# Attention and convolution stage of a fused encoder layer: operands in PSUM, softmax by half units, sums grouped on GpSimd

## Chip, cores and metric

The kernel runs on all 8 cores of one Trainium2 chip, one program for all. Each core has its own slice of the sequence. The metric is device microseconds of the slowest core; lower is better.

## What is computed

One layer of a streaming encoder. What matters here is the part between the input projection and the output projection:

```
proj = x @ w_in                                   # q, k, v, and the two halves a, gate of the conv input
q, k = partial_rotary(q), partial_rotary(k)
attn = softmax(q k^T / 8 with a sink per head, window of 2 chunks) v
c_in = a * sigmoid(gate)
c    = silu(layer_norm(depthwise_conv31(c_in)))
h    = layer_norm(ALPHA * x + concat(attn, c) @ w_out)
# behind it: up projection, ConvFFN, down projection, gated per-layer embedding, layer norm
```

## The kernel before

Activations lie transposed: 128 features by tokens. Each core takes 256 prompt tokens with a halo, plus a few sample tokens. Every matmul is in split fp32: weights and inputs are cut into a high part (cast to fp32r, on ScalarE) and a low part (raw minus high), and three products are summed (`multiply`, L472 to L474).

**Weight panels.** Weights come as panels of 128x1024 in one order. For each panel SyncE's queue issues a transfer into `w_raw` (3 slots), ScalarE casts it to `w_hi` (L780), GpSimd subtracts to get `w_lo` (L430; 6 slots), and TensorE multiplies. The transfer of panel n waits until `w_lo` of panel n-3 is made. Panels 0 to 13 are gate and a of the four conv blocks, then k, v, q0 to q3. Panels 14 to 16 and 20 are the attention half of the output projection, 17 to 19 and 21 the conv half.

**Order by hand.** Each engine has one program whose calls are written out in order, with semaphores between engines. `SUMS_BEHIND` and `PRODUCTS_BEHIND` say behind which panel GpSimd and ScalarE do how many steps of conv block 1: ScalarE makes 31 products from PSUM (L770), GpSimd adds them up (L456, L462). Conv blocks 0 and 2 are done on VectorE, 31 taps each (L1056, input in PSUM, accumulator in SBUF). Block 3 is split: 22 taps on TensorE as matmuls with diagonal matrices (L499), 9 on VectorE (`late_taps`, L1080 to L1089) from `g_pe`, a copy in SBUF.

**Attention.** `rotate` (L1100 to L1106): shuffle of the projection, product with cos and product of the shuffled tile with sin, sum. Three units: 0 and 1 of 128 rows and 8 heads, 2 of 64 rows and 2 heads. For each unit: scores on TensorE (L544), `maxima` on VectorE (L1119 to L1128), exponentials on ScalarE (L831), `divide` on VectorE (L1134 to L1139), transposes on TensorE (L553), copy on ScalarE (L840), mix with the values on TensorE (L565), copy to `att_raw` (L850), then cast to `mix_hi` (L934) and `att_lo` (L1314). Beside that lie `sample_conv` (L1169 to L1182) and the sum of block 3 (L1095). When `cnv_raw` of all blocks is there, TensorE forms its mean (L693); then the output projection of the attention half starts (L472, from `mix_hi`), and the layer norm of the conv goes on beside it: centring (L1320), squares (L943), variance (L700), root (L947), reciprocal (L1187), silu (L953), `state_taps` (L1157) and `p_lo` (L1323) on VectorE in between.

Of the kernel before, what the change touches and what calls it, by code (L numbers as in the profile page):

```python
# [5 lines left out]
F32 = mybir.dt.float32  # L6
# [6 lines left out]
P = 128  # L13
# [95 lines left out]
CONV_BANK = 6  # L109
# [5 lines left out]
UNIT_BANKS = (slice(2, 4), slice(0, 2), slice(4, 6))  # L115
# [6 lines left out]
TAPS_BEFORE = (9, 10, 2, 1)  # L122
# [9 lines left out]
LATE = (4, 4, 1, 0)  # L132
# [10 lines left out]
PRODUCTS_BEHIND = {8: 2, 9: 2, 10: 2, 11: 2, 12: 2, 13: 2, 14: 2, 15: 6, 16: 6, 17: 5}  # L143
SUMS_BEHIND = {7: 1, 8: 1, 9: 1, 10: 1, 11: 1, 12: 1, 13: 1, 14: 8, 15: 8, 16: 8}
assert sum(PRODUCTS_BEHIND.values()) == sum(SUMS_BEHIND.values()) == CONV_K
TAP_RING = 14
PIECES = [slice(k, k + 2) for k in range(0, KB, 2)]
# [44 lines left out]
def build(nc, I, O):  # L192
# [3 lines left out]
    def place(name, cols, dt=F32, offset=None):  # L196
# [22 lines left out]
    assert PE_TAPS * P <= 2 * KB * QW  # L219

    mix_hi = place("mix_hi", [KB, QW], F32R)
    att_base = at[0]
    att_lo = place("att_lo", [HB, QW], F32R)
    att_raw = place("att_raw", [HB, QW], F32, offset=att_base)
# [54 lines left out]
    smx, smax, snm, ssk, ssum, sesk, sden, sinv = (  # L279
        place(name, [UNITS, N_HEADS]) for name in ("smx", "smax", "snm", "ssk", "ssum", "sesk", "sden", "sinv"))  # L280
# [6 lines left out]
    def prm(name, k=0, n=1):  # L287
# [16 lines left out]
                         "turn_done", "probt_done", "o_done", "att_done"))  # L304
    att_hi_done, att_lo_done, cnv_hi_done, cnv_lo_done, z_done, h_hi_done, h_ready, masked = (
# [36 lines left out]
    def head_cols(u, h):  # L342

        n = unit_heads(u) // N_KV
        return range(8)[UNIT_BANKS[u]][h // n], slice(h % n * P, h % n * P + P)

    with nc.Block() as block:
# [70 lines left out]
        def _(pool):  # L418
# [48 lines left out]
        def _(pe):  # L467
# [25 lines left out]
            def conv_taps(count):  # L493

                for k in range(conv_at[0], conv_at[0] + count):
                    if k == 0:
                        pe.wait_ge(diag_done, 3)
                        pe.wait_ge(glu_done, PE_BLOCK + 1)
# [49 lines left out]
            def turn(u):  # L548
                rows = unit_rows(u)
                pe.wait_ge(prob_done, u + 1)  # L550
                for h in range(unit_heads(u)):
# [4 lines left out]
            def mixed(u):  # L556
                bank = range(8)[UNIT_BANKS[u]][0]
                pe.wait_ge(probt_done, u + 1)
                if u == 0:
                    pe.wait_ge(vtok_done, len(V_ROUNDS))  # L560
                for kv in range(N_KV):
                    r, hs = slice(HD * kv, HD * kv + HD), slice(HB * kv, HB * kv + HB)
# [10 lines left out]

            def out_half(e):
                kind, m = e
                panel, out = weights(e), ps[:, bank_of(e), 0:QW]
                if kind == "att":
                    pe.wait_ge(att_lo_done, 2)
# [81 lines left out]
            pe.wait_ge(x_lo_done, len(PIECES) + 1)  # L660
# [18 lines left out]
            turn(0)  # L679
# [885 lines left out]
```

## Time and profile before

| | us |
|---|---|
| median of 3 runs | 396.58 |
| the three runs | 375.46, 396.58, 400.29 |
| profiled execution, its own time | 373.28 |
| its span, core 3 (slowest) | 371.3 |
| spans of the eight cores | 365.8 to 371.3 |
| busy: PE, VectorE, ScalarE, GpSimd | 334.0, 236.5, 206.0, 266.4 |

The time of an execution is the span of its slowest core and about 2 us around it. Busy shares are means over stages with different limits: from 145 us on TensorE is nearly always busy, between 60 and 100 us it is not.

### The profile page before, as it was taken

Reading aid. Unit: us, or ns where it says so; the run is one execution under the profiler, and the core shown is the slowest. Engines: PE = TensorE matmul, PEld = TensorE weight load, DVE = VectorE, ACT = ScalarE, POOL = GpSimd, SP = SyncE. Lnnn points to the kernel's source line nnn. Section 1 sums busy time; section 2 is a strip of 40 time slices with the busy share of each in tenths; the row PEclk is TensorE's granted clock in tenths of the full one; section 3 lists DMA queues with packets and bytes.
Section 4 is the critical chain, followed back from the end, with each engine's and each line's share of the span. In section 5 each row is a group of like instructions: output and inputs, shape, how many; then the busy total and the mean of one; then the engine's idle time right before and its main releaser. Section 6 shows DMA issues by size and latency. Waiting matters only on the chain.

```text
span 371.3 us, 6589 instructions; the slowest of 8 cores (365.8 to 371.3 us)
## 1 busy us (share of the span) xinstructions
PE 334.0 (90%) x2558; PEld 325.2 (88%) x2558; DVE 236.5 (64%) x469; ACT 206.0 (55%) x370; POOL 266.4 (72%) x147
## 2 busy tenths in 40 slices
PE   1898999495899696999999999999999999999990
PEld 1798999384699586999999999999999999999990
DVE  2685999999765647277775877868669820001146
ACT  3526669435873668366575676766575543334233
POOL 2658999992209655399886989979788888886503
PEclk9999999868999988999999999999999999999996
DMA  6994653113013705345755565655564664565203
GB/s 160 252 293 170 179 168 110 57 56 115 0 59 117 200 24 169 108 165 181 222 166 176 178 214 186 194 193 169 177 204 147 189 206 161 163 199 166 61 0 116
DMA packets 20286, 56.38 MB, mean 152 GB/s; under 512 B 4128, under 2 KB 6688, under 8 KB 20256
## 3 DMA queue, kind: packets, MB, share of 16 engines
q1 hardware_dynamic: 20256, 55.97, 48.8%
q8 instruction: 20, 0.33, 0.3%
q14 instruction: 10, 0.08, 0.1%
HBM read 54.35 MB, written 1.72 MB: 151 GB/s over the span
## 4 chain that ended last, share of the span: by engine, by line
PE 65%; DVE 18%; DMA 7%; ACT 5%; POOL 3%; issue 1%; SPq 1%; DVEq 0%; ACTq 0%
PE ps L472 20%; PE ps L473 20%; PE ps L474 20%; DMA w_raw<-in_panels 7%; DVE acc L1056 5%; POOL w_lo L430 3%; DVE acc L1080 3%; ACT w_hi L780 2%; DVE turned L1103 1%; DVE ps L1187 1%; PE ps L553 1%; DVE x_lo L1144 1%; DVE snm L1127 1%; DVE res L1430 1%; DVE turned L1100 1%
## 5 line engine op out<-in xcount | busy, mean ns | idle before, releaser
L430 POOL TENSOR_TENSOR w_lo<-w_raw,w_hi 128x1024 fp32r<-128x1024 f32 (+2 forms) x102 | 236.7, 2334 | 78.6 <-ACT w_hi L780 77.8
L780 ACT CAST w_hi<-w_raw 128x1024 fp32r<-128x1024 f32 (+2 forms) x102 | 103.6, 1018 | 96.6 <-DMA w_raw<-in_panels 88.7
L472 PE MATMUL ps<-h_hi,w_hi 128*128 128x264 f32 (+1 forms) x416 | 118.8, 286 | 2.9 <-ACT ple L962 2.9
L474 PE MATMUL ps<-h_hi,w_lo 128*128 128x264 f32 (+1 forms) x416 | 118.6, 285 | 0.0
L473 PE MATMUL ps<-h_lo,w_hi 128*128 128x264 f32 (+1 forms) x416 | 118.5, 285 | 0.0
L472 PEld LDWEIGHTS ps<-h_hi,w_hi 128*128 128x128 f32 x416 | 79.1, 190 | 3.0 <-issue 3.0
L473 PEld LDWEIGHTS ps<-h_lo,w_hi 128*128 128x128 f32 x416 | 79.2, 190 | 0.0
L474 PEld LDWEIGHTS ps<-h_hi,w_lo 128*128 128x128 f32 x416 | 78.7, 189 | 0.0
L472 PE MATMUL ps<-f_hi,w_hi 128*128 128x262 f32 x176 | 50.4, 286 | 0.0
L474 PE MATMUL ps<-f_hi,w_lo 128*128 128x262 f32 x176 | 50.0, 284 | 0.0
L473 PE MATMUL ps<-f_lo,w_hi 128*128 128x262 f32 x176 | 49.9, 284 | 0.0
L472 PE MATMUL ps<-x_hi,w_hi 128*128 128x320 f32 (+2 forms) x112 | 36.0, 321 | 10.7 <-DVE x_lo L1144 9.3
L474 PE MATMUL ps<-x_hi,w_lo 128*128 128x320 f32 (+2 forms) x112 | 35.3, 315 | 0.0
L473 PE MATMUL ps<-x_lo,w_hi 128*128 128x320 f32 (+2 forms) x112 | 35.3, 315 | 0.0
L1395 DVE TENSOR_TENSOR res<-res,ps 128x262 f32<-128x262 f32 x8 | 3.4, 428 | 48.4 <-PE ps L474 48.4
L473 PEld LDWEIGHTS ps<-f_lo,w_hi 128*128 128x128 f32 x176 | 33.3, 189 | 0.1
L472 PEld LDWEIGHTS ps<-f_hi,w_hi 128*128 128x128 f32 x176 | 33.2, 189 | 0.1
L474 PEld LDWEIGHTS ps<-f_hi,w_lo 128*128 128x128 f32 x176 | 33.2, 188 | 0.0
L472 PEld LDWEIGHTS ps<-x_hi,w_hi 128*128 128x128 f32 x112 | 21.8, 195 | 11.6 <-issue 8.0
L1251 DVE SCALAR_TENSOR_TENSOR u_out<-ps,par,u_out 128x262 f32<-128x262 f32 x44 | 21.6, 491 | 10.4 <-ACT u_out L864 8.4
L864 ACT ACTIVATE u_out<-ps,par 128x262 f32<-128x262 f32 x44 | 24.9, 566 | 5.4 <-PE ps L474 5.4
L1258 DVE TENSOR_TENSOR u_out<-u_out,u_add 128x4 f32<-128x4 f32 x22 | 27.9, 1270 | 0.0
(190 smaller groups left out, 546.1 us busy)
## 6 DMA issues: line engine op xcount, KB each, us to landing
w_raw<-in_panels SPq DMA_DIRECT2D x90, 512.0 KB, 4.3
w_raw<-in_panels SPq DMA_DIRECT2D x8, 384.0 KB, 4.5
x_raw<-in_xT SPq DMA_DIRECT2D x4, 320.0 KB, 6.9
out_y<-res SPq DMA_DIRECT2D x4, 262.0 KB, 2.2
w_raw<-in_panels SPq DMA_DIRECT2D x4, 256.0 KB, 7.0
x_raw<-in_xT SPq DMA_DIRECT2D x1, 384.0 KB, 7.4
p_raw<-in_pT SPq DMA_DIRECT2D x1, 262.0 KB, 6.7
cos<-in_cos SPq DMA_DIRECT2D x1, 208.0 KB, 7.0
```

What stands on the lines that cost most here:

```text
L430: pool.tensor_tensor(w_lo[:, n % WS, c], w_raw[:, n % RS, c], w_hi[:, n % WS, c].bitcast(F32), ALU.subtract).then_inc(w_lo_done, 1)
L472: pe.matmul(out, w_hi[:, sl, c], hi, start=first, stop=False)
L473: pe.matmul(out, w_hi[:, sl, c], lo, start=False, stop=False)
L474: return pe.matmul(out, w_lo[:, sl, c], hi, start=False, stop=last)
L553: mm = pe.transpose(ps[0:P, bank, cols.start:cols.start + rows], prob[0:rows, u, h, :], ident[0:rows, 0:rows])
L780: act.copy(w_hi[:, n % WS, c], w_raw[:, n % RS, c]).then_inc(w_hi_done, 1)
L864: act.activation(u_out[:, n % 2, half, :], ps[:, bank_of(e), 0:FW], ACT.Identity, bias=par[:, blk + 3:blk + 4], scale=par[:, blk:blk + 1]) ...
L1056: ins = dve.scalar_tensor_tensor(dst, src, w, dst, ALU.mult, ALU.add)
L1080: ins = dve.scalar_tensor_tensor(dst, src, w, dst, ALU.mult, ALU.add)
L1100: own.step(dve.stream_shuffle(tmp, src, SHUFFLE))
L1251: own.step(dve.scalar_tensor_tensor(dst, src[:, 1:1 + FW], par[:, blk + 1:blk + 2], dst, ALU.mult, ALU.add))
L1258: own.step(dve.tensor_tensor(r, r, u_add[:, b - 1:b + 1, :], ALU.add))
```

## The change

- **VectorE, conv block 3:** g of block 3 stays in PSUM. `late_taps` reads it there, and there are 15 of them, TensorE keeps 16 (`TAPS_BEFORE` 4, 6, 2, 2, 2). ScalarE copies it to `g_pe` for TensorE.
- **Rotation:** the product with sin is taken first, from PSUM, and the product is shuffled (the sign of the sin table is turned on the host).
- **Softmax:** exponentials are written in place in PSUM; exp, divide, transpose and its copy go by half units (4 heads). The negated maximum is made in one operation from negated sinks (`minus_sinks`); the difference for the sink comes after it with its own semaphore.
- **Mixed values:** `att_raw` goes. `mix_hi` is cast from PSUM and `att_lo` is made from PSUM, unit by unit.
- **GpSimd:** 24 sums of block 1 stand behind panel 14 in place of 8 each behind 14, 15 and 16. The low part of the x halo moves from VectorE to GpSimd, behind panel 5.
- **ScalarE:** the second sigmoid stands after the cast of panel 4 in place of panel 6; panel 18 is cast after the attention; the last 5 products stand apart.
- **VectorE order:** `sample_conv` stands between the divides of unit 1; **TensorE order:** the conv mean stands ahead of the mix of unit 1. Banks move: unit 2 takes banks 6 and 7 (those of block 3 and block 1), the conv sum and mean bank 5.

```diff
-CONV_BANK = 6
+CONV_BANK = 5
-UNIT_BANKS = (slice(2, 4), slice(0, 2), slice(4, 6))
+UNIT_BANKS = (slice(2, 4), slice(0, 2), slice(6, 8))
-TAPS_BEFORE = (9, 10, 2, 1)
+TAPS_BEFORE = (4, 6, 2, 2, 2)
-LATE = (4, 4, 1, 0)
+LATE = (4, 3, 2, 3)
-SUMS_BEHIND = {7: 1, 8: 1, 9: 1, 10: 1, 11: 1, 12: 1, 13: 1, 14: 8, 15: 8, 16: 8}
+SUMS_BEHIND = {7: 1, 8: 1, 9: 1, 10: 1, 11: 1, 12: 1, 13: 1, 14: 24}
+HALO_BEHIND = 5
...
@@ gpsimd
+                if n == HALO_BEHIND:
+                    pool.wait_ge(x_hi_done, len(PIECES) + 1)
+                    pool.tensor_tensor(x_lo[:, :, 0:G0], x_raw[:, :, 0:G0], x_hi[:, :, 0:G0].bitcast(F32), ALU.subtract).then_inc(halo_lo_done, 1)
@@ tensor
             conv_taps(TAPS_BEFORE[1])
-            turn(0)
+            turn(0, 0)
             conv_taps(TAPS_BEFORE[2])
-            turn(1)
+            turn(0, 1)
+            conv_taps(TAPS_BEFORE[3])
+            turn(1, 0)
+            conv_taps(TAPS_BEFORE[4])
             mixed(0)
-            conv_taps(TAPS_BEFORE[3])
-            turn(2)
+            turn(1, 1)
+            turn(2, 0)
+            conv_mean()
             mixed(1)
             mixed(2)
@@ scalar
             cast(2)
             cast_to[0] = 3
             sigmoid(0)
-            casts_behind(("gate", 0))
+            for n in range(3, HALO_BEHIND):
+                cast(n)
             sigmoid(1)
+            cast(HALO_BEHIND)
             act.wait_ge(x_in[len(PIECES)], 16)
             act.copy(x_hi[:, :, 0:G0], x_raw[:, :, 0:G0]).then_inc(x_hi_done, 1)
+            cast_to[0] = HALO_BEHIND + 1
+            casts_behind(("gate", 0))
...
-            act.wait_ge(conv_done, 2)
-            act.wait_ge(vtok_done, len(V_ROUNDS))
+            act.wait_ge(late_done, 1)
+            act.wait_ge(tap_ready, CONV_K)
             act.copy(unit_scores(2), ...).then_inc(filled, 1)
-            exps(0)
-            exps(1)
-            exps(2)
-            take_turned(0)
-            take_turned(1)
+            exps(0, 0)
+            exps(0, 1)
+            exps(1, 0)
+            take_turned(0, 0)
+            exps(1, 1)
+            take_turned(0, 1)
+            exps(2, 0)
+            take_turned(1, 0)
             take_mixed(0)
-            take_turned(2)
+            take_turned(1, 1)
+            take_turned(2, 0)
             take_mixed(1)
-            act.copy(mix_hi[:, 0:HB, FHALO:CW], att_raw[:, :, FHALO:CW]).then_inc(att_hi_done, 1)
             take_mixed(2)
@@ vector
-                own.step(dve.stream_shuffle(tmp, src, SHUFFLE))
-                own.wait()
-                own.step(dve.tensor_tensor(src, src, cos[:, c0:c0 + w], ALU.mult))
-                own.step(dve.tensor_tensor(tmp, tmp, sin[:, c0:c0 + w], ALU.mult))
+                own.step(dve.tensor_tensor(scaled_sin, src, sin[:, c0:c0 + w], ALU.mult))
+                own.step(dve.tensor_tensor(src, src, cos[:, c0:c0 + w], ALU.mult))
+                own.step(dve.stream_shuffle(swapped, scaled_sin, SHUFFLE))
...
-                own.step(dve.scalar_tensor_tensor(most, top, SCALE, sk, ALU.mult, ALU.max))
-                own.wait()
-                dve.tensor_scalar(less, most, -1.0, None, ALU.mult)
-                dve.tensor_tensor(sunk, sk, most, ALU.subtract).then_inc(neg_max, 1)
+                dve.scalar_tensor_tensor(less, top, -SCALE, minus, ALU.mult, ALU.min).then_inc(neg_max, 1)
+                dve.wait_ge(neg_max, u + 1)
+                dve.tensor_tensor(sunk, sk, less, ALU.add).then_inc(sunk_done, 1)
...
-            taps(0, 4)
-            x_low(len(PIECES), slice(0, KB), slice(0, G0))
-            taps(0, CONV_K - 18)
+            taps(0, CONV_K - 14)
...
             maxima(0)
             maxima(1)
-            late_taps(LATE[2])
-            divide(0)
+            divide(0, 0)
+            divide(0, 1)
             maxima(2)
-            divide(1)
-            late_taps(LATE[3])
-            divide(2)
-            late_taps(CONV_K - PE_TAPS - sum(LATE))
+            divide(1, 0)
             sample_conv()
+            divide(1, 1)
+            divide(2, 0)
             take_pe_conv()
```

## Rows read from the trace of the kernel before

**Rows 1.** The list of cores: the slowest one.
```profile
core 3: 371.3 us, clock 0.964
```
**Rows 2.** The chain that ended last, 31 to 99 us, its sum by line.
```profile
by line: DVE acc L1056 25.7%; DVE acc L1080 13.8%; DVE turned L1103 6.8%; PE ps L553 4.6%; DVE x_lo L1144 4.3%; DVE snm L1127 4.2%; DVE turned L1100 3.6%; DVE smx L1123 3.5%; DVE ps L1102 3.5%; PE ps L499 3.1%; PE ps L565 3.1%; issue 2.3%; 
```
**Rows 3.** By windows: length, busy PE, PEld, DVE, ACT, POOL (instructions), clock, DMA.
```profile
72.00:82.00 10.00, 9.53 (x83) 8.04 (x84) 9.83 (x15) 3.35 (x19) 9.92 (x12) 0.52 0.16 52
84.00:88.00 4.00, 0.18 (x1) 0.00 (x0) 3.90 (x7) 3.00 (x17) 2.32 (x2) 1.00 0.54 146
```
**Rows 4.** GpSimd by time: start, length, instruction, how many, idle before and releaser.
```profile
31.41 10.24 POOL L430 TENSOR_TENSOR w_lo<-w_raw,w_hi 128x1024 fp32r<-128x1024 f32 x4 [0.32 <-ACT w_hi L780]
...
57.50 6.04 POOL L456 TENSOR_TENSOR pacc<-pacc,tap 128x258 f32<-128x258 f32 x8
...
81.04 0.64 POOL L462 TENSOR_TENSOR cnv_raw<-pacc 128x258 f32<-128x258 f32 x1
81.64 4.68 POOL L430 TENSOR_TENSOR w_lo<-w_raw,w_hi 128x1024 fp32r<-128x1024 f32 x2
99.20 2.40 POOL L430 TENSOR_TENSOR w_lo<-w_raw,w_hi 128x1024 fp32r<-128x1024 f32 x1 [12.88 <-ACT w_hi L780]
```
**Rows 5.** VectorE by time, same columns: the instructions that meet GpSimd's.
```profile
34.03 2.99 DVE L1144 TENSOR_TENSOR x_lo<-x_raw,x_hi 128x768 fp32r<-128x768 f32 x1
36.94 5.20 DVE L1056 SCALAR_TENSOR_TENSOR acc<-ps,par,acc 128x258 f32<-128x258 f32 x13
...
68.43 1.82 DVE L1080 SCALAR_TENSOR_TENSOR acc<-g_pe,par,acc 128x258 f32<-128x258 f32 x2
...
72.33 5.28 DVE L1080 SCALAR_TENSOR_TENSOR acc<-g_pe,par,acc 128x258 f32<-128x258 f32 x4
...
81.83 2.21 DVE L1127 TENSOR_SCALAR snm<-smax 128x8 f32<-128x8 f32 x1
84.03 2.57 DVE L1080 SCALAR_TENSOR_TENSOR acc<-g_pe,par,acc 128x258 f32<-128x258 f32 x1
...
100.39 1.31 DVE L1157 TENSOR_TENSOR u_add<-u_state,par 128x44 f32<-128x44 f32 x1
```
**Rows 6.** VectorE, 31 to 99 us, grouped by line and shape: busy us, mean ns.
```profile
L1103 DVE TENSOR_TENSOR turned<-turned,sin 128x264 f32<-128x264 f32 x4 | 3.9, 978 | 0.0
...
L1102 DVE TENSOR_TENSOR ps<-ps,cos 128x264 f32<-128x264 f32 x4 | 1.8, 442 | 0.1
```
**Rows 7.** ScalarE by time: a late cast and the third sigmoid.
```profile
37.53 1.05 ACT L780 CAST w_hi<-w_raw 128x1024 fp32r<-128x1024 f32 x1 [0.68 <-DMA w_raw<-in_panels]
...
39.22 0.43 ACT L808 ACTIVATE gate<-ps 128x320 f32<-128x320 f32 x1
```
**Rows 8.** VectorE by time: gates of blocks 1 and 2, softmax, sample conv.
```profile
31.78 0.50 DVE L1039 TENSOR_TENSOR ps<-ps,gate 128x320 f32<-128x320 f32 x1 [5.56 <-ACT gate L808]
...
42.57 0.49 DVE L1039 TENSOR_TENSOR ps<-ps,gate 128x320 f32<-128x320 f32 x1
...
78.99 0.62 DVE L1127 TENSOR_SCALAR snm<-smax 128x8 f32<-128x8 f32 x1
...
87.42 1.22 DVE L1139 TENSOR_TENSOR prob<-prob,sinv 128x1024 f32<-128x1024 f32 x1
...
91.62 0.17 DVE L1169 TENSOR_TENSOR g_smp<-g_tail,par 128x24 f32<-128x24 f32 x1
...
94.78 0.42 DVE L1095 TENSOR_TENSOR cnv_raw<-ps,acc 128x258 f32<-128x258 f32 x1
```
**Rows 9.** TensorE by time: scores, a transpose, mix, conv mean, output projection.
```profile
72.47 4.73 PE L544 MATMUL ps<-k_ext,q 64*64 64x128 f32 x64 [4.99 <-DVE q L1106]
...
94.87 1.09 PE L565 MATMUL ps<-prob_t,v_tok 128*64 128x256 f32 x8
...
96.13 2.05 PE L693 MATMUL ps<-cnv_raw,mean 128*128 128x264 f32 x8
99.26 0.36 PE L472 MATMUL ps<-mix_hi,w_hi 128*128 128x264 f32 x1 [1.08 <-DVE att_lo L1314]
...
102.26 1.94 PE L700 MATMUL ps<-sq,mean 128*128 128x264 f32 x8
```

More of the change, by code:

```diff
@@ L546, in scores, with turn @@
                 mm.then_inc(s_done, 1)
-            def turn(u):
+            def turn(u, half):
                 rows = unit_rows(u)
-                pe.wait_ge(prob_done, u + 1)
-                for h in range(unit_heads(u)):
+                pe.wait_ge(prob_done, HALVES.index((u, half)) + 1)
+                for h in range(unit_heads(u))[half_heads(u, half)]:
                     bank, cols = head_cols(u, h)
@@ L572, in mixed, with conv_mean @@
                 mm.then_inc(o_done, 1)
+            def conv_mean():
+                pe.wait_ge(smp_conv_done, 1)
+                pe.wait_ge(pool_conv_done, 1)
+                pe.wait_ge(conv_done, 2)
+                pe.wait_ge(pe_conv_done, 1)
+                for n, c in enumerate((0, 2, POOL_BLOCK, PE_BLOCK)):
+                    mm = pe.matmul(ps[:, CONV_MEAN_BANK, 0:QW], mean4[:], cnv_raw[:, c, :], start=n == 0, stop=n == HB - 1)
+                mm.then_inc(mean_done, 1)
             def out_half(e):
@@ L703, in _ @@
                 out_half(("att", m))
-            for m in range(4, 6):
-                out_half(("att", m))
+            out_half(("att", 4))
+            pe.wait_ge(centred, HB)
+            out_half(("att", 5))
             for m in range(EARLY1):
@@ L835, in take_turned @@
[L835 to L842 removed]
+                    s = ps[0:rows, bank, cols]
@@ L1137, in divide, with att_low @@
                 own.wait()
-                pr = prob[0:rows, u, 0:heads, :]
-                dve.tensor_tensor(pr, pr, inv.unsqueeze(2).broadcast_to([rows, heads, P]), ALU.mult
+                dve.tensor_tensor(prob[0:rows, u, hs, :], half_cols(u, half, rows, P), inv.unsqueeze(2).broadcast_to([rows, hs.stop - hs.start, P]), ALU.mult
                                   ).then_inc(prob_done, 1)
+            def att_low(u):
+                dve.wait_ge(att_hi_done, u + 1)
+                for view, src in mixed_parts(u):
+                    ins = dve.tensor_tensor(view(att_lo), src, view(mix_hi).bitcast(F32), ALU.subtract)
+                ins.then_inc(att_lo_done, 1)
             def x_low(n, b, c):
@@ L1482, in tables @@
         cos[h:h + half] = cos[h + half:h + ROT] = np.cos(ang)
-        sin[h:h + half] = -np.sin(ang)
-        sin[h + half:h + ROT] = np.sin(ang)
+        sin[h:h + half] = np.sin(ang)
+        sin[h + half:h + ROT] = -np.sin(ang)
     return cos, sin
```

160 lines of the change are left out of this document (82 added, 78 removed).

## The prediction, made before the changed kernel ran

> **What bounds it now.** I read the list of cores first: core 3 sets the end, with a span of 371.3 us [rows 1]; the profiled execution took 373.28, so about 2.0 us lie around the span. Then the chain that ended last. From 145 us on it is TensorE on panel after panel. Between 31 and 99 us it is mostly VectorE: its taps, late taps, rotations and softmax [rows 2]. The table by windows gives the same picture: from 72 to 82 us VectorE is busy for 9.83 of 10 us at a TensorE clock of 0.52, and from 84 to 88 us TensorE has 0.18 us of work in 4 [rows 3]. So the question is when the output projection of the attention half can start, 99.26 us before [rows 9] (I call it the handover), and whether what is gained there survives.
>
> Then I laid VectorE beside GpSimd in time. Instructions that read two tiles in SBUF, and SBUF-to-SBUF scalar operations, grow when GpSimd is at work. A negation of 8 columns took 2.21 us from 81.83; GpSimd made low parts from 81.64 to 86.32. A late tap behind it took 2.57 us and ended at 86.60. The halo's low part took 2.99 us, and u_add, 44 columns, took 1.31 us and ended just behind the low part that ran from 99.20 [rows 4, 5]. Taps that read PSUM go on at 0.40 us each whatever GpSimd does (13 in 5.20 us) [rows 5]. In the rotations the product with cos, from PSUM, takes 442 ns and the product with sin, from SBUF, 978 [rows 6]. That is what the change attacks. But it also moves waits, and I follow those step by step.
>
> **Step 1, the front.** The second sigmoid comes earlier, so VectorE loses its wait of 5.56 us before block 1's gate product [rows 8]. That alone gives nothing if VectorE then waits at block 2's gate product, at 42.57 before. This needs the third sigmoid, which stands behind panel 9's cast. That cast waited for its transfer, and ran at 37.53 [rows 7]; the transfer waits for the low part of panel 6, which ended about 33.8 (first of four from 31.41) [rows 4]. The halo's low part now goes ahead of it on GpSimd. GpSimd took 0.755 us for 258 columns (8 in 6.04) and 2.40 for 1024 [rows 4], so I estimate 1.85 us for 768. Panel 9's transfer, cast and the sigmoid move by about that less the earlier start of 0.3: 1.6 us. The sigmoid was done at 39.65 [rows 7], now 41.3. VectorE has by then finished block 0 even if it started as late as before (31.78 + 0.7 + 17 x 0.40 + 0.5 = 39.8). It starts block 2 at 41.35: **-1.2 us**, and the 2.9 us of halo work taken from VectorE are worth no more than that.
>
> **Step 2, to the last rotation.** Before: 42.57 to 72.4, 29.9 us. Products with sin lay on the chain for 6.8% of 68 us = 4.6, those with cos for 3.5% = 2.4 [rows 2]; from PSUM they should cost alike: -2.2. Of the late taps four lay here, about 3.4 us at the 0.91 of the pair at 68.43 and a little less for the first two; now twelve do, at 0.40 = 4.9 [rows 5]: +1.5. Block 2's closing sum reads two accumulators in SBUF and now meets panel 14's low part: 0 to 2.4, I take +0.6 because it comes near that part's end. The last rotation ends at 41.35 + 29.8 = 71.15: **-1.3 us** in all.
>
> The Trainium skill, "VectorE: DVE Perf Modes", section on the TRN2 errata, gives 120 cycles of fixed cost for an input in PSUM against 58 from SBUF at 0.96 GHz. By that the 15 late taps would lose 15 x 0.065 = 1.0 us against undisturbed reads of SBUF. The trace has no undisturbed late tap; against the disturbed ones the PSUM taps win.
>
> **Step 3, maxima.** Before, four late taps (5.28 us [rows 5]) stood between rotation and maxima; the negated maximum of unit 0 was there at 79.6 [rows 8]. Now three taps and the closing sum: 1.2 + 0.4, and 0.5 for a running sum of GpSimd (0.91 less 0.40), so 73.3. Scores of unit 0 are half of 4.73 us [rows 9], TensorE again slow after an idle time: 73.6. Maximum of 1024 columns, about 1.2 as the divide of that size, and one small operation on two SBUF tiles, 0.2 + 0.5: 75.4, **-4.2 us**. The operation taken out is the 0.62 and 2.21 us negation.
>
> **Step 4, GpSimd's low parts.** This is where I expect the gain to go. GpSimd is about 1 us later by the halo, starts its 24 sums at 58.4 and ends them at 58.4 + 24 x 0.755 + 0.64 = 77.2. Then it makes the low parts of panels 15, 16, 17 without a break: 77.2 to 84.4. Unit 1's scores end at 71.2 + 4.73 = 75.9, mask 0.7 and maximum 1.2: VectorE arrives at 77.8 with a small operation on two SBUF tiles. Such operations are still there: the negated maximum, the sink's difference, each half's denominator, all of the sample conv. If each waits for the low part in flight, three low parts let three of them through. Queued behind them are the large divides, which read PSUM and need no such turn; TensorE's transposes and ScalarE's copies wait for those. Between is one choice: one or two small operations per low part. With two at the first one it is the second half's denominator that waits for 84.4.
>
> From there on, from the divide of 1.22 us for 1024 columns (half: 0.6 and 0.45 of small operations = 1.05) and the sample conv's 3.15 us (91.62 to 94.78) [rows 8]: half 1.05, unit 2's maximum 0.75, half of unit 1 1.05, sample conv 3.15, other half 1.05, unit 2 0.75, block 3's sum 0.4: 92.6. Conv mean 2.05, which now stands ahead of unit 1's mix, mix 1.1 [rows 9], cast about 0.65 and low parts 0.85 (half and about two thirds of the 1.22): handover at 97.3, **-2.0 us**. With one per low part 98.4 (-0.9); with no wait at all 92.0 (-7.3).
>
> The Trainium skill, "SBUF — State Buffer", section Who interferes with whom, says that a VectorE instruction with two SBUF inputs contends with a GpSimd instruction that reads SBUF, and that the later one blocks. By that rule no small operation that starts inside a low part is spared, and the handover lies at 97.3 to 98.4. The 2.21 us negation agrees.
>
> **Step 5, behind it.** Panels 18 and 19 are both cast after the attention; before, one (its low part at 99.20 [rows 4]). So two low parts of 2.4 us meet `state_taps` and `p_lo` on VectorE, in front of the reciprocal. The u_add row shows 1.3 us for one such meeting [rows 5]. About 1 us of slack lay there by my count of the new order; I take **+0.6** (0 to 2.4). The rest of the conv norm and all panels behind follow their inputs, so the shift stays. Costs of nothing: the exponentials in place, the casts from PSUM and the diagonal tiles lie on engines that wait or ahead of 31 us; six diagonal taps fewer shorten TensorE's work where it waits anyway.
>
> **Sum.** -2.0 + 0.6 = -1.4: 373.28 - 1.4 = **371.9 us** (-0.4%).
>
> **Rivals.** *The port waits do not bite* (0.27): small operations slip in between GpSimd's instructions. For it: before, at 78.99 the same negation took only 0.62 us beside sums [rows 8]. Against it: the 2.21 and 2.57 us beside low parts. It gives -7.3: 366.0, and with half of step 5's cushion or an earlier third sigmoid somewhat under. *TensorE's clock makes it slower* (0.15): from about 78 to 93 us TensorE has only transposes, one mix and six diagonal taps. From 72 to 82 us, after 4.99 us idle, it ran at a mean of 0.52 [rows 3, 9], nearly all at the lower level of 1.2 GHz. If that level holds for conv mean, mix and the first two blocks of the output projection (2.05 + 1.1, and 3.0 from 99.26 to the variance at 102.26 [rows 9]), they take as long again, up to 6 us; from 1.4 us on the change loses. Half to all of it, say 5: 376.9. The forecast keeps 0.58, with a range of its own of 369 to 374.
>
> **Numbers.** 365.8 is 2% under 373.28, 380.7 is 2% over; 2% is about what this measurement tells from no change. Faster 0.17: somewhat over half of the first rival. Slower 0.05: the clock with waits on top. Same 0.78. Of the three runs shown one, 375.46, lies near the profiled execution and the median is 396.58, 6.2% above it; the trace shows nothing of what the longer ones did. At the profile's level the range is 364 to 377. If the time is taken at the median's level, 371.9 becomes 395, so the upper end is set there.
>
> **What would show it.** Right: block 2's gate product at 41 to 42 us with idle time before it; PSUM taps at 0.40; late taps done near 73; small VectorE operations of 1 to 2.4 us beside low parts from 77 to 84; handover at 97 to 98. Wrong: those at 0.15 to 0.2 us (handover near 92), or a clock of 0.5 behind the handover.

## The result, and the profile after

The changed kernel takes 381.9 us (median of four runs, 380.33 to 382.39). The kernel before took 373.28 to 375.46 where it was undisturbed, and the ratio of changed to before is **1.0186, with a 95% interval of 1.0150 to 1.0222**: slower by 1.9%, where 0.4% faster was forecast. The interval lies wholly above 1; whether the loss reaches 2% it leaves open. (Executions in which one die ran slower throughout, as 396.58 and 400.29 of the kernel before, are left out of this and all comparisons below.)

The list of cores, which the prediction read only for its slowest entry [rows 1], shows two groups:

```profile
core 0: 377.3 us, clock 0.954
core 1: 376.2 us, clock 0.955
core 2: 377.4 us, clock 0.955
core 3: 368.3 us, clock 0.963
core 4: 365.4 us, clock 0.972
core 5: 369.1 us, clock 0.958
core 6: 366.9 us, clock 0.962
core 7: 380.6 us, clock 0.951
```

Four cores have 365.4 to 369.1 us, at or under the forecast's span of 369.9; four have 376.2 to 380.6, at a lower mean clock. The other three executions show the same two groups with other members: cores 1 to 5 at 376.6 to 380.3, core 1 alone at 378.5, cores 1 and 2 at 380.0 and 375.5, and every other core at 372.2 or less. So it is neither a die nor a core. VectorE by time on core 7 and GpSimd on the same core (they answer to [rows 4, 5]) show why:

```profile
35.10 2.27 DVE L1094 TENSOR_TENSOR cnv_raw<-acc 128x258 f32<-128x258 f32 x1
...
59.29 17.55 DVE L1094 TENSOR_TENSOR cnv_raw<-acc 128x258 f32<-128x258 f32 x1
76.88 0.55 DVE L1114 TENSOR_SCALAR acc<-ps,par 128x258 f32<-128x258 f32 x1
```

```profile
34.70 7.29 POOL L456 TENSOR_TENSOR w_lo<-w_raw,w_hi 128x1024 fp32r<-128x1024 f32 x3
...
57.57 2.41 POOL L456 TENSOR_TENSOR w_lo<-w_raw,w_hi 128x1024 fp32r<-128x1024 f32 x1
59.92 16.64 POOL L485 TENSOR_TENSOR pacc<-pacc,tap 128x258 f32<-128x258 f32 x24
76.64 0.70 POOL L491 TENSOR_TENSOR cnv_raw<-pacc 128x258 f32<-128x258 f32 x1
```

L1094 is a closing sum, `acc + acc` into `cnv_raw`: at 35.10 us block 0's, at 59.29 block 2's. Undisturbed such a sum takes 0.43 us. Block 2's begins inside panel 14's low part, and it ends at 76.84 us, 0.2 us into GpSimd's own closing sum (L491). Ahead of that one GpSimd waits for its last sum to be complete: a pause of 0.08 us, its first since the low part. So VectorE did not wait for one instruction of GpSimd. It waited for all 25. (Block 0's met low parts that follow each other without a pause, and was done at 37.37, when the first of them had ended; more on this behind experiment 12.)

Core 3 has the same program and the same meeting:

```profile
55.78 1.40 DVE L1094 TENSOR_TENSOR cnv_raw<-acc 128x258 f32<-128x258 f32 x1
...
69.91 4.09 DVE L1119 TENSOR_TENSOR acc<-acc 128x258 f32<-128x258 f32 x1
73.92 1.21 DVE L1161 TENSOR_REDUCE smx<-ps 128x8 f32<-128x1024 f32 x1
75.16 1.66 DVE L1163 SCALAR_TENSOR_TENSOR snm<-smx,nsk 128x8 f32<-128x8 f32 x1
76.86 2.27 DVE L1165 TENSOR_TENSOR ssk<-par,snm 128x8 f32<-128x8 f32 x1
```

```profile
54.51 2.38 POOL L456 TENSOR_TENSOR w_lo<-w_raw,w_hi 128x1024 fp32r<-128x1024 f32 x1
56.86 16.85 POOL L485 TENSOR_TENSOR pacc<-pacc,tap 128x258 f32<-128x258 f32 x24
73.79 0.70 POOL L491 TENSOR_TENSOR cnv_raw<-pacc 128x258 f32<-128x258 f32 x1
74.46 6.94 POOL L456 TENSOR_TENSOR w_lo<-w_raw,w_hi 128x1024 fp32r<-128x1024 f32 x3
```

Here the closing sum got in when the low part ended, after 1.40 us. The second one, of block 3's late taps (L1119), was not so lucky: it waited through the last sums to the same pause, 4.09 us. The two small softmax operations behind it waited for low parts. What differs between core 3 and core 7 at block 2's closing sum is not visible in their rows: it began 1.27 us into the low part on core 3 and 1.72 on core 7, but 1.73 on core 4, which passed, and 1.55 on core 1, which did not, against 1.54 on core 5, which did.

On cores 0, 1, 2 and 7 L1094 took 17.55 to 17.77 us, on cores 3 to 6 0.97 to 1.40, with 4.06 to 4.11 for L1119. What it does to the other engines stands in the table by windows, core 7 first, then core 3 (columns as in [rows 3]):

```profile
68.00:77.00 9.00, 0.01 (x1) 0.04 (x1) 8.96 (x2) 0.72 (x4) 8.92 (x14) 0.61 0.00 0
88.00:96.00 8.00, 7.61 (x78) 6.45 (x79) 6.16 (x16) 3.58 (x21) 0.00 (x0) 0.50 0.01 2
```

```profile
68.00:77.00 9.00, 7.19 (x77) 6.09 (x78) 8.86 (x11) 0.51 (x2) 8.92 (x12) 0.50 0.00 0
```

From 68 to 77 us core 7's TensorE has 0.01 us of work, because the q rotations queue behind the closing sum; its scores come at 88.39 at a clock of 0.50. The handover (first matmul of the attention half, [rows 9]):

```profile
109.39 0.36 PE L501 MATMUL ps<-mix_hi,w_hi 128*128 128x264 f32 x1 [1.44 <-DVE att_lo L1181]
```

```profile
97.06 0.36 PE L501 MATMUL ps<-mix_hi,w_hi 128*128 128x264 f32 x1 [1.43 <-DVE att_lo L1181]
```

Core 7 is at 109.39 and core 3 at 97.06; in the kernel before all cores lay between 96.60 and 99.26. The 12.3 us between the two cores add up from these rows and their neighbours. L1094 starts 3.5 later on core 7 and lasts 16.15 longer. Core 7 then has no wait at L1119 (-3.66), and it meets no low part at the small operations (1.66 + 2.27 + 0.34 against 3 x 0.17: -3.76). Against that it waits 1.57 for slow scores (1.35 and 0.22), and its conv mean and mix run at the full clock (2.02 + 1.09 against 3.06 + 1.68: -1.63). Sum: 12.2.

### The profile page after: what moved, and what is told of

It reads as the page before. It is cut to its first block, busy times and chain, and to the rows that moved or that the text cites. A ratio compares the mean times of both kernels' runs of the same rounds, so it can differ in the third digit from the quotient of the medians.

```text
span 380.6 us, 6580 instructions; the slowest of 8 cores (365.4 to 380.6 us)
## 1 busy us (share of the span) xinstructions
PE 332.2 (87%) x2546; PEld 322.0 (85%) x2546; DVE 230.5 (61%) x478; ACT 205.7 (54%) x369; POOL 266.4 (70%) x148
## 3 DMA queue, kind: packets, MB, share of 16 engines
HBM read 54.35 MB, written 1.72 MB: 147 GB/s over the span
## 4 chain that ended last, share of the span: by engine, by line
PE 62%; DVE 18%; DMA 7%; ACT 5%; POOL 3%; SPq 2%; issue 2%; DVEq 0%; ACTq 0%
PE ps L501 19%; PE ps L502 19%; PE ps L503 19%; DVE cnv_raw L1094 5%; DMA w_raw<-in_panels 4%; POOL w_lo L456 3%; DVE acc L1085 3%; DMA x_raw<-in_xT 2%; ACT w_hi L815 2%; PE ps L574 1%; DVE ps L1229 1%; DVE acc L1110 1%; DVE prob L1175 1%; DVE res L1468 1%; DVE turned L1135 1%
## 5 line engine op out<-in xcount | busy, mean ns | idle before, releaser
L1085 DVE SCALAR_TENSOR_TENSOR acc<-ps,par,acc 128x258 f32<-128x258 f32 x58 | 23.3, 476 | 0.0
```

What stands on the lines that cost most here:

```text
L1085: ins = dve.scalar_tensor_tensor(dst, src, w, dst, ALU.mult, ALU.add)
```

## The experiments

Unless said otherwise each is the changed kernel with one edit. `.then_inc(...)` at the ends of lines is left out in the edits. A time without a ratio is that of one execution and has no interval.

**1. Shorter runs of sums.**

```diff
-SUMS_BEHIND = {..., 14: 24}
+SUMS_BEHIND = {..., 14: 8, 15: 8, 16: 8}
```

> The changed kernel with one part undone: GpSimd's 24 sums stand in three groups of 8 behind panels 14, 15 and 16 again. Run theory (an operation of VectorE with two inputs in SBUF, caught by an unbroken run of GpSimd's sums, waits until the run ends): block 2's closing sum waits for at most one group, 8 x 0.69 = 5.5 us, in place of 17.6; handover at 96 to 99 us on all cores, time 367 to 371. Rival, something else in the change is what costs (16 diagonal taps, the order on ScalarE): the stall of 17 us or the time of about 381 stays.

Measured: 384.24 to 385.46 us, ratio 1.0289 (1.0232 to 1.0345): slower still. L1094 took 22.1 to 22.3 us on five cores, where 5.5 at most was expected. Core 3, VectorE and GpSimd:

```profile
56.97 22.33 DVE L1094 TENSOR_TENSOR cnv_raw<-acc 128x258 f32<-128x258 f32 x1
```

```profile
57.81 5.63 POOL L485 TENSOR_TENSOR pacc<-pacc,tap 128x258 f32<-128x258 f32 x8
63.41 2.35 POOL L456 TENSOR_TENSOR w_lo<-w_raw,w_hi 128x1024 fp32r<-128x1024 f32 x1
65.72 5.51 POOL L485 TENSOR_TENSOR pacc<-pacc,tap 128x258 f32<-128x258 f32 x8
71.20 2.33 POOL L456 TENSOR_TENSOR w_lo<-w_raw,w_hi 128x1024 fp32r<-128x1024 f32 x1
73.50 5.51 POOL L485 TENSOR_TENSOR pacc<-pacc,tap 128x258 f32<-128x258 f32 x8
79.09 0.71 POOL L491 TENSOR_TENSOR cnv_raw<-pacc 128x258 f32<-128x258 f32 x1
```

The wait goes through the low parts between the groups and ends, again, 0.2 us into L491. Once VectorE has lost its turn, low parts and sums alike go ahead of it, and GpSimd's next pause ends the wait. The long group is not the fault: with two low parts more in it (2 x 2.35) the unbroken stretch is only longer, and so is the wait (22.3 against 17.6).

**2. One input from PSUM.** The last tap of each block writes its result to PSUM, over g, which nobody needs any more, so that the closing sum reads one accumulator there. A wait of VectorE ahead of that tap comes with it; it was not tried alone.

```diff
+    if k == CONV_K - 1:
+        own.wait()
+    out = ps[:, IN_BANK["a", c], 0:CW] if k == CONV_K - 1 else dst
-    ins = dve.scalar_tensor_tensor(dst, src, w, dst, ALU.mult, ALU.add)
+    ins = dve.scalar_tensor_tensor(out, src, w, dst, ALU.mult, ALU.add)
...
-    dve.tensor_tensor(cnv_raw[:, c, 0:CW], acc[:, 0, :], acc[:, 1, :], ALU.add)
+    dve.tensor_tensor(cnv_raw[:, c, 0:CW], ps[:, IN_BANK["a", c], 0:CW], acc[:, 1, :], ALU.add)
```

> The changed kernel with the 24 sums in one run, but the closing sums of VectorE's conv blocks have one input in PSUM: the last tap writes its result there. Run theory: the closing sums of blocks 0 and 2 and of the late taps take about 0.45 us on every core, though the run of 24 stays; block 2's no 17.6 us, the late one no 4.1; handover at 93 to 97 us, time 363 to 368. Rival (the cost lies elsewhere in the change): about 381, handover up to 109.

Measured: **369.93 us (368.3 to 371.3), ratio 0.9883 (0.9822 to 0.9945)**, spans 362.3 to 369.5, handover 91.50 to 96.47. All closing sums take 0.43 us on all eight cores, as expected; the time is above the 363 to 368 expected. Core 5:

```profile
57.30 0.43 DVE L1097 TENSOR_TENSOR cnv_raw<-ps,acc 128x258 f32<-128x258 f32 x1
...
72.61 1.85 DVE L1169 SCALAR_TENSOR_TENSOR snm<-smx,nsk 128x8 f32<-128x8 f32 x1
74.50 0.17 DVE L1171 TENSOR_TENSOR ssk<-par,snm 128x8 f32<-128x8 f32 x1
...
76.62 0.88 DVE L1169 SCALAR_TENSOR_TENSOR snm<-smx,nsk 128x8 f32<-128x8 f32 x1
77.53 2.26 DVE L1171 TENSOR_TENSOR ssk<-par,snm 128x8 f32<-128x8 f32 x1
```

This removes the loss and leaves a gain, 1.2% on the kernel before: the waits of the closing sums are the whole of the loss, and this version beats both kernels. The small operations still wait. The first of them, unit 0's negated maximum (1.85 us here, 0.95 to 2.17 over the cores), does not wait for a low part but for the last of the 24 sums, and it too ends at GpSimd's pause: at 74.46 on this core, where L491 starts at 74.52.

**3. Is it the form of the instruction?** Closing sums as scalar_tensor_tensor, times 1.0.

```diff
-    dve.tensor_tensor(cnv_raw[:, c, 0:CW], acc[:, 0, :], acc[:, 1, :], ALU.add)
+    dve.scalar_tensor_tensor(cnv_raw[:, c, 0:CW], acc[:, 0, :], 1.0, acc[:, 1, :], ALU.mult, ALU.add)
```

> The changed kernel with its closing sums written as scalar_tensor_tensor (times 1.0, plus), both inputs still in SBUF: the form that the late taps of the kernel before had, which took turns with the sums at 0.87 us each. Run theory: the form does not matter, some cores still show 17 us for block 2's closing sum and all about 4 us for the late one; time 380 to 382. Rival (the form of the operation decides): closing sums of 0.9 us on all cores, time 364 to 369.

Measured: 379.16 to 381.09 us, ratio 1.0153 (1.0088 to 1.0217); 17.7 to 17.9 us on cores 0, 1, 2, 3 and 7, 1.3 to 2.2 on the others. The form does not matter.

**4. A real pause between GpSimd's sums.** GpSimd waits ahead of each sum for its own last one, not for the last but one.

```diff
-                        if k >= 4:
-                            pool.wait_ge(pool_step, marks[k - 4])
+                        own.wait()
```

> The changed kernel with a wait of each of GpSimd's sums for the sum just before it, in place of the one before that: the run of 24 is no longer issued ahead. Run theory, in the sharper form that the port is only given over where GpSimd really pauses between two operations: closing sums pass after at most one sum, under 1.2 us; the sums are spaced by more than 0.69 us, perhaps 0.8, so the run ends 2 to 3 us later; handover at 96 to 100, time 367 to 371. Rival (a pause of the sequencer changes nothing, the run counts as such): 17 us stalls, 380 to 383.

Measured: L1094's counterpart 1.06 to 1.84 us, the late closing sum 0.44 to 0.51, on all eight cores; 24 sums took 20.93 us (core 3) instead of 16.7. The time was 373.78 us, where 367 to 371 was expected. With pauses nothing is starved. Together with experiment 1, whose waits run through 27 instructions to the first pause, this shows what ends a long wait. It does not show what starts one, for cores 3 to 6 of the changed kernel got in without a pause.

**5. Closing sums as in version 2, sums in groups of 8, 8, 8.**

```diff
-SUMS_BEHIND = {..., 14: 24}
+SUMS_BEHIND = {..., 14: 8, 15: 8, 16: 8}
```

> Closing sums with one input in PSUM, as in the last set, and GpSimd's sums in three groups of 8 again. It tells what the grouping alone is worth once the closing sums no longer wait. Low parts of panels 15 and 16 then lie ahead of the softmax and only one (17) beside it, but the sums end 4.5 us later. Theory (the small operations of the softmax wait for low parts in flight): two low parts fewer beside the softmax, up to 3 us gained against the 24 in a run; 365 to 369 us. Rival (grouping is indifferent once nothing is caught): within 1 us of 369.9.

Measured: 370.26 us; spans of 366.4 to 368.5. The closing sums take 0.43. But now the small operation behind unit 0's maximum is caught:

```profile
70.76 7.01 DVE L1169 SCALAR_TENSOR_TENSOR snm<-smx,nsk 128x8 f32<-128x8 f32 x1
```

5.6 to 7.0 us for 8 columns, on all eight cores, to the pause ahead of L491 (here at 77.8). So the length of the wait goes by GpSimd's stream, not by how much VectorE wants. The time is about that of version 2 nevertheless.

**6. The long group in the kernel before.** The kernel before with all 24 sums behind panel 14.

```diff
-SUMS_BEHIND = {..., 14: 8, 15: 8, 16: 8}
+SUMS_BEHIND = {..., 14: 24}
```

> The kernel before with one part of the change alone: 24 sums behind panel 14. Block 2's closing sum (two accumulators in SBUF) then falls into the middle of the run. If such a sum loses the port until GpSimd pauses: about 12 us for it, on all cores or on most, time 380 to 388. If it is the rest of the change that makes it lose: it takes its turn in under 1.2 us, as the products with sin do in the kernel before, and the time stays at 372 to 377.

Measured: 376.58 us against 373 to 375. Its block 2 closing sum (L1065) took 0.48 to 0.49 on all cores, in the midst of the run of sums, and its products with sin 0.77 to 0.81. The long run of sums alone starves nobody here. It costs all the same: the handover came at 101.43 in the mean of the cores against 98.25, and the late closing sum met a low part on six cores (2.45 to 2.58). Why not, if two SBUF inputs and an unbroken stream are all it takes? Experiments 7 to 12 are about that.

**7. An operation ahead.** In the kernel before what meets GpSimd is mostly issued while another VectorE operation runs. Here a 128-column copy from PSUM stands between the wait and each closing sum.

```diff
                     own.wait()
+                    dve.tensor_copy(prob[:, 2, 0, :], ps[:, IN_BANK["a", c], 0:P])
                     dve.tensor_tensor(cnv_raw[:, c, 0:CW], acc[:, 0, :], acc[:, 1, :], ALU.add)
```

> The changed kernel with a small copy from PSUM (128 columns, its result unused) between VectorE's own wait and each closing sum, so that the closing sum is issued behind a running operation. Theory P (an operation that comes out of a semaphore wait loses to GpSimd's unbroken stream, one that is issued behind a running operation takes turns, as the late taps of the kernel before did at 0.87 us): all closing sums under 1.3 us but for the rest of a low part in flight; about 367 to 371. Theory Q (the operands decide: both inputs are the two accumulators): some cores still show 17 us, all about 4 us for the late one; 380 to 383.

Measured: 379.43 us; 17.4 to 17.6 us on cores 0 to 3, 0.8 to 1.1 on 4 to 7 (late closing sum 3.87 to 3.89). The theory fell.

**8. Another tile as second input.** The next to last tap writes into the row of `cnv_raw`, so that the two inputs lie in different tiles.

```diff
+    out = cnv_raw[:, c, 0:CW] if k == CONV_K - 2 else dst
...
-    dve.tensor_tensor(cnv_raw[:, c, 0:CW], acc[:, 0, :], acc[:, 1, :], ALU.add)
+    dve.tensor_tensor(cnv_raw[:, c, 0:CW], acc[:, 0, :], cnv_raw[:, c, 0:CW], ALU.add)
```

> The changed kernel with the odd accumulator's last tap written to the row of the conv output, so that the closing sum's two SBUF inputs lie in different tiles, far apart; the wait ahead of it stays. Theory Q (the operands decide): closing sums take turns, under 1.3 us, about 367 to 371. Theory P (the wait ahead decides): unchanged, 17 us on some cores and 4 us for the late sum on those that passed; 380 to 383.

Measured: 380.36 us; 17.6 to 17.8 us on cores 2, 3 and 6, 1.1 to 2.4 on the others, late closing sum 4.07 to 4.09. That theory fell too.

**9. Late taps from SBUF, on top of version 2.**

```diff
-    dst, src, w = acc[:, n % 2, :], ps[:, IN_BANK["a", PE_BLOCK], k:k + CW], prm(...)
+    dst, src, w = acc[:, n % 2, :], g_pe[:, k:k + CW], prm(...)
```

> The version whose closing sums read one accumulator from PSUM, with the 15 late taps of block 3 reading g in SBUF again, so that each has two inputs in SBUF. Theory operation: late taps win their turn between GpSimd's sums wherever they stand, as in the kernel before (0.87 us each there). Then they take 0.87 to 0.95 us each, 13 to 14 us in place of 6, GpSimd's sums beside them last 0.91 instead of 0.74, none of them lasts over 1.1, and the handover comes 6 to 8 us later than 94, near 101. Theory stream: GpSimd's unbroken stream of the changed kernel wins over everything that has to wait. Then the first late tap that has to wait lasts to the end of the sums, some 15 us, and the handover comes at 105 to 110.

Measured: 385.82 us. On seven cores the first late tap took 16.74 to 17.07, on core 6 all took their turn. Core 0, then core 6:

```profile
57.32 16.82 DVE L1120 TENSOR_SCALAR acc<-g_pe,par 128x258 f32<-128x258 f32 x1
```

```profile
56.59 0.89 DVE L1120 TENSOR_SCALAR acc<-g_pe,par 128x258 f32<-128x258 f32 x1
...
58.15 1.85 DVE L1116 SCALAR_TENSOR_TENSOR acc<-g_pe,par,acc 128x258 f32<-128x258 f32 x2
```

Late taps have no privilege. The operation caught here has one tensor input, from SBUF to SBUF. Taps that met no one took as long from SBUF (three in 1.27 us) as from PSUM (three in 1.26). The first meeting decided, and on the core that passed it all later ones passed. It began 0.01 us into a sum on that core, and 0.00 to 0.02 us into one on five of those that were caught: the moment does not decide it either.

**10. The closing sum of the late taps beside the sums, in the kernel before.**

```diff
-LATE = (4, 4, 1, 0)
+LATE = (4, 5, 0, 0)
```

> The kernel before with all nine late taps ahead of the maxima (4 and 5), so that their closing sum, two accumulators in SBUF, stands beside GpSimd's second and third group of sums; before it stood behind them and took 0.43 us. Theory operation: a closing sum that has to wait loses to GpSimd's stream in this kernel too. It starts about 0.3 us into a sum at 76 to 78 us and lasts until GpSimd pauses ahead of its own closing sum at 81, 3 to 5 us. Theory stream, something of the changed kernel is needed: it takes its turn, 0.6 to 0.9 us. Block 2's closing sum, which arrives 0.54 us into a sum on every core, stays at 0.48 to 0.50 in either case.

Measured: 380.95 us, and a surprise. On seven cores everything passed: L1089, which had to wait, took 0.84, so "a closing sum that waits loses" fell. On core 4 the product of k with sin, an instruction that comes ahead of anything that was edited, did this (VectorE, then GpSimd):

```profile
50.56 25.23 DVE L1103 TENSOR_TENSOR turned<-turned,sin 128x416 f32<-128x416 f32 x1
```

```profile
51.84 2.44 POOL L430 TENSOR_TENSOR w_lo<-w_raw,w_hi 128x1024 fp32r<-128x1024 f32 x1
54.21 5.58 POOL L456 TENSOR_TENSOR pacc<-pacc,tap 128x258 f32<-128x258 f32 x8
...
75.42 0.87 POOL L462 TENSOR_TENSOR cnv_raw<-pacc 128x258 f32<-128x258 f32 x1
```

25.23 us, a span of 378.9 where the other cores have 367.8 to 371.1. The edit moves a later instruction, so **the kernel before is exposed to the same wait**, only less often: one of 24 cores in three profiles was caught by it (none in its own and in experiment 6, one here). One unprofiled run of the kernel before took 381.35 us with a single core at 379.3 and a clock of 0.950, which looks the same; no trace of it was taken, so that is not shown.

**11. The old rotation in the changed kernel** (shuffle first, the product with sin from SBUF).

```diff
-                own.step(dve.tensor_tensor(scaled_sin, src, sin[:, c0:c0 + w], ALU.mult))
-                own.step(dve.tensor_tensor(src, src, cos[:, c0:c0 + w], ALU.mult))
-                own.step(dve.stream_shuffle(swapped, scaled_sin, SHUFFLE))
+                own.step(dve.stream_shuffle(tmp, src, SHUFFLE))
+                own.step(dve.tensor_tensor(src, src, cos[:, c0:c0 + w], ALU.mult))
+                own.step(dve.tensor_tensor(tmp, tmp, sin[:, c0:c0 + w], ALU.mult))
```

> The changed kernel with the old rotation: shuffle first, the product with sin reads two tiles in SBUF. Theory step: such a product takes a turn between GpSimd's instructions, and from then on VectorE arrives at the same point of GpSimd's instruction on every core, as in the kernel before (0.53 to 0.55 us into a sum on all eight). The product with sin of k, some 4 us ahead of block 2's closing sum, then makes all eight cores alike: the closing sum is short on all or over 17 us on all. Theory chance: what decides lies elsewhere, and the closing sum is over 17 us on two to five cores and under 2.5 on the others, as in every version so far.

Measured: 387.53 us. The product of k with sin took 20.7 to 20.9 us on cores 0, 2, 3, 4 and 6 and 1.2 to 1.7 on 1, 5 and 7:

```profile
54.43 20.85 DVE L1132 TENSOR_TENSOR turned<-turned,sin 128x416 f32<-128x416 f32 x1
```

What was tossed for moved to an earlier instruction. Behind it the "step" half of the theory held. On the three cores that passed, block 2's closing sum began 2.12 to 2.13 us into its low part and took 0.55 to 0.56, and the late one began 0.57 to 0.58 into a sum and took 0.43 to 0.44. In the kernel before L1065 begins 0.53 to 0.55 us into a sum on all eight cores. On core 3 of the kernel before, VectorE and GpSimd by time:

```profile
63.35 0.48 DVE L1065 TENSOR_TENSOR cnv_raw<-acc 128x258 f32<-128x258 f32 x1
```

```profile
62.80 0.74 POOL L456 TENSOR_TENSOR pacc<-pacc,tap 128x258 f32<-128x258 f32 x1
```

It is done in 0.48 to 0.50 us on every core. That the moment alone spares it is not so: in experiment 7 the late closing sum began 0.56 to 0.62 us into a sum and was caught on all four cores that met one. Taking turns keeps the two engines in step; the GpSimd sum that yields lasts 0.91 to 0.94 us in place of 0.74. With the new rotation and late taps from PSUM the two engines no longer meet ahead of block 2's closing sum, so it arrives at any point, 0.3 to 1.9 us into the low part over the versions, and mostly has to wait.

**12. Small meetings in between.** One more operation of 8 columns behind each q rotation; its result is overwritten.

```diff
             rotate_q(0)
+            own.step(dve.tensor_tensor(ssk[:, 0, :], nsk[:, 0:N_HEADS], nsk[:, 0:N_HEADS], ALU.add))
```

> The changed kernel with one added operation of 8 columns and two inputs in SBUF on VectorE behind each of the four rotations of q (its result is overwritten). In the changed kernel and its versions a core whose first meeting with GpSimd's stream was short lost the second one 13 to 14 us later every time (4.06 to 4.11 us at 24 sums, 8.7 at 8, 8, 8), while in the kernel before meetings 1 to 4 us apart all took their turn. Theory recency: a turn taken a few us ago keeps the next one short. Then on cores whose block 2's closing sum is short, the four small operations and the late closing sum all take under 1 us; on the other cores, over 17 us at the first as before. Theory operation: the small operations may pass, but the late closing sum, which has to wait, still loses, 3.8 to 4.1 us. If each meeting were a toss of its own, the small operations would be long on about half the cores.

Measured: 380.5 us. L1094 was long on five cores. Of the three that passed, core 7 had all four small ones at 0.16 to 0.68 and L1119 at 0.43; cores 1 and 4 passed three (0.39 to 0.79) and lost the fourth, 3.45 us, to the pause behind the sums:

```profile
69.23 3.45 DVE L1344 TENSOR_TENSOR ssk<-nsk 128x8 f32<-128x8 f32 x1
```

"A recent turn protects" fell (the third was 3.1 us earlier), and so did "the kind of operation decides". What makes one waiting operation win and the next lose stays open. Over the changed kernel and its versions with the closing sum in SBUF and no pause (the changed kernel, experiments 1, 3, 7, 8 and 12) L1094 or its counterpart was long on 26 of 48 cores. None of the sizes, forms, tiles, moments and instructions ahead that were tried decides it.

The rows of the first 130 us of all 16 profiles (128 cores) narrow it down in two ways that no experiment tested. First, VectorE never lost at a boundary between two low parts, in 215 cases that were held up there. On the same 48 cores block 0's closing sum, the same operation from the same line, began in a low part (once in the halo's) that another followed without a pause, and took 2.65 us at most. On core 0 of the changed kernel GpSimd's rows show no pause from that sum (34.04 us, 1.12 long) to 74.06, so an unbroken stretch is not enough. Every wait that outlasted its first boundary had a sum of GpSimd on one side of it. Second, a wait that began in a sum which had itself been held up by VectorE (0.91 us or more) never lasted over 2.7 us, in 160 cases; of 166 that began in an undisturbed one (0.81 or less), 28 lasted over 2.8 us, up to 16.8. Back to back the two engines take turns. A first meeting beside sums is where a turn can be lost.

**13 and 14. Step 4 by itself.** Version 2, with GpSimd held ahead of panel 15's low part until unit 0's sink difference is made, and of 16's until unit 1's.

```diff
+                if n in (15, 16):
+                    pool.wait_ge(sunk_done, n - 14)
                 low_part(n, panel_parts(n)[0])
```

> The version whose closing sums read one accumulator from PSUM, with GpSimd held ahead of panel 15's low part until unit 0's sink difference is made, and ahead of panel 16's until unit 1's is. It tests step 4 of the prediction, that small operations which wait for low parts cost about 5 us at the handover (97.3 against 92.0). Theory low parts: unit 0's and 1's small operations take 0.15 to 0.2 us in place of 1.85, 0.88 and 2.26 in the version without the wait; a later small operation may meet a low part once, 1 to 2 us. The handover comes 2 to 3 us earlier than its 91.5 to 96.5, and the time is about 367.5 against 369.9. Rival theory, the cover: those low parts move 2 us later and stall the denominators instead, or TensorE's clock takes the gain back; the handover and the time stay within 1 us.

> The same kernel as the one in which GpSimd waits for the sink differences ahead of panels 15 and 16, timed in more rounds. If it keeps its gain over the version without the wait (369.93, ratio to the kernel before 0.988), the ratio is 0.982 to 0.986; if that gain was chance, 0.986 to 0.990. All closing sums stay at 0.43 us.

Measured: 366.99 and 368.55 us in the first series, 367.48 to 369.92 in the second with a ratio of **0.9846 (0.9803 to 0.9889)**. VectorE on core 3 of the first:

```profile
71.88 0.96 DVE L1171 SCALAR_TENSOR_TENSOR snm<-smx,nsk 128x8 f32<-128x8 f32 x1
72.87 0.17 DVE L1173 TENSOR_TENSOR ssk<-par,snm 128x8 f32<-128x8 f32 x1
...
75.91 0.17 DVE L1173 TENSOR_TENSOR ssk<-par,snm 128x8 f32<-128x8 f32 x1
...
77.01 1.53 DVE L1179 TENSOR_TENSOR sden<-ssum,sesk 128x4 f32<-128x4 f32 x1
...
79.83 1.00 DVE L1171 SCALAR_TENSOR_TENSOR snm<-smx,nsk 64x2 f32<-64x2 f32 x1
```

The 2.26 at the second sink difference is gone, 1.53 and 1.00 come instead of 1.39 and 0.15. Unit 0's negated maximum, expected at 0.15 to 0.2, still takes 0.94 to 2.88 over the sixteen cores: it waits for the sums, which this edit leaves alone. Unit 1's stays at 0.88. So one of three waits went, and the mean handover of the eight cores is 93.1 and 93.4 against 94.4: 1.0 to 1.2 us, where 2 to 3 were expected. The interval overlaps with version 2's, so this is the best time seen, but not shown to be better than 2.

## Why the prediction was wrong

**The step that failed** is the term of step 2: "Block 2's closing sum reads two accumulators in SBUF and now meets panel 14's low part: 0 to 2.4, I take +0.6". The meeting was foreseen and so was the operation. The size was 0.5 to 1.0 us on four cores and 17.1 to 17.3 on four (17.55 to 17.77 less 0.43). The bound was the error: 2.4 is one low part, from rows where one low part stood between VectorE and its turn [rows 5]. No row shown of before had a wait for more than one instruction of GpSimd, and the prediction took that for a limit. The upper bound from the rows at hand was the rest of the unbroken stretch: what is left of the low part, 24 sums and no pause, which the prediction had itself computed in step 4 (58.4 to 77.2). With four of eight cores caught and the slowest core setting the time, the toss was as good as lost. The same error, smaller, is in **step 3**: "0.5 for a running sum of GpSimd" measured 3.7 (L1119 4.09, less 0.4) on the cores where it met one.

**Step 1, the idle time as foreseen, the size not.** Block 2's gate product starts at 39.20 to 43.32 us over the cores (mean 40.67, 40.94 before), with 3.2 to 6.0 us of idle time before it. The forecast, for core 3, was 41.35 after 42.57; it came at 39.82. The halo's low part took 1.85 us as estimated, but on core 3 it ran from 29.81 to 31.66, and the low part behind it began at 31.63, only 0.2 later than before ([rows 4] 31.41), so the third sigmoid was not moved (39.28, [rows 7] 39.22). On core 7 the halo ran at 32.89, between two low parts, and the gate product came at 43.32, about as the step has it.

**Step 2, else right.** The late taps went on at 0.40 us each from PSUM (three in 1.26). Products with sin fell from a mean of 978 ns [rows 6] to 420. From gate product to last rotation core 3 took 28.9 us, forecast 29.8.

**Step 3.** The late closing sum was done at 74.0, forecast 73.3, and unit 0's negated maximum at 76.8, forecast 75.4: earlier front, longer wait.

**Step 4, right on the cores that escaped.** Low parts 15 to 17 ran from 74.46 to 81.40 on core 3 and stalled small operations (1.66, 2.27), one per low part. Its handover came at 97.06, forecast 97.3 (98.4 with one per low part). Two errors cancel: low parts 2.7 us earlier than forecast, and conv mean and mix at a mean clock of 0.63 from 90.71 to 95.38 us (3.06 and 1.68 us against 2.05 and 1.1), which was not in the sum. Experiments 13 and 14 tried to take the waits out: one went, two others grew, and 1.0 to 1.2 us came back of the 5 between 97.3 and 92.0; whether the rest is there to be had was not shown.

The rule of the Trainium skill weighed there ("SBUF — State Buffer", Who interferes with whom) has the one that issues first hold the shared ports for its whole instruction, while the other blocks. Each wait of block 2's closing sum here began while GpSimd's instruction was already running, which agrees. That a wait is one instruction long, as the prediction read it, does not: 17.6 and 25.2 us were measured, and 24 sums that began after VectorE's operation went ahead of it. The 2.21 us negation, which the prediction names as agreeing, reads one tile only (`snm<-smax`, [rows 5]), so it is no case of two inputs. The other rule weighed ("VectorE: DVE Perf Modes", TRN2 errata), from which the prediction worked out an estimate of 0.065 us more per tap from PSUM, is not borne out: three undisturbed taps took 1.27 us from SBUF and 1.26 from PSUM.

**Step 5, near in sum, not in its terms.** `u_add` took 1.51 and `u_part` 2.41 beside two low parts on core 3, as foreseen, 3.5 us more than undisturbed (0.22 each), and 2.4 more than in the kernel before, where `u_add` alone had waited (1.31, [rows 5]). The slack there was not 1 us but 1.89, the idle time ahead of the reciprocal before. So the reciprocal still began at 102.94 against 104.73 before, 1.8 earlier where the handover was 2.2 earlier. +0.4, forecast +0.6.

**The sum** on core 3 alone: -3.0 us of span (368.3 against 371.3), forecast -1.4. Of this 1.8 is there at the reciprocal; the rest arises behind it and was not followed. The cores that set the end: +9.3 (380.6).

**Rivals.** "The port waits do not bite" is refuted by the rows above. "TensorE's clock makes it slower" is there, at about 1.6 us on core 3, but not as the cause: in version 2 conv mean took 3.18 us too, on a core with a span of 369.5. The case that came, the same port wait with no limit but GpSimd's next pause, had no place among the rivals; the 0.05 for slower was given to the clock.

## What to carry to other kernels

Beside an unbroken stretch of GpSimd instructions, bound the wait of a VectorE operation between SBUF tiles by the whole stretch up to GpSimd's next pause, not by one instruction, and multiply the chance by the number of cores. Here that bound was reached only where sums of 0.7 us stood in the stretch, and beside low parts alone the wait stayed within one. Taking the meetings out of most of the work does not make the one that is left cheap: give that one an input in PSUM too (0.43 us on every core here), or GpSimd a pause. And look at all cores before reading one.

## What was not expected of the hardware

- VectorE operations waited for GpSimd to its own next pause, of 0.08 us: a closing sum of 0.43 us took 17.6 and 22.3, the product of k with sin (1.1 us in the kernel before) 20.8 and 25.2. One of 8 columns waited 7.0 us.
- GpSimd's sums went on at 0.69 us each all the while: the one that waits costs the other nothing. Where they take turns, a sum lasts 0.91 to 0.94 in place of 0.74.
- TENSOR_TENSOR, SCALAR_TENSOR_TENSOR and TENSOR_SCALAR from SBUF to SBUF were all caught; operations with one input in PSUM and one in SBUF, taps and closing sums alike, were not: none of 8920 over 258 columns took more than 0.50 us, in any profile.
- Which cores are caught changed from one execution of the same kernel to the next, by their spans.
- Between two low parts VectorE always got its turn, though GpSimd did not pause there either.
